# Which expert's weights are held beside the ring, how many chunks are fetched ahead, and the order of the last products

## The diff under test

The stash grows from six chunks to eight, so that the whole gate and up weights of place 10 are in it; a slab of its own (HOLD) and a third part of BIG hold the two more. What lay in that part of BIG (the router's weights, logits, gates, ranks, biases) moves to spent parts of the constants' table and to other slabs; the router's weights are loaded earlier, the experts' biases later. The four late chunks are now the gate weights of place 30 (HELD) instead of 21; they are issued in place 22, behind its gate chunks. At the end the last down product goes into `bank_up`, with one chunk ahead of the combine of place 30 and three behind it, and the last turned weights go into a copy of their own. In the last norm VectorE computes the mean of the first half, which ScalarE did. The scratch for GpSimd's DMA descriptors shrinks.

```diff
-STASH = 6
+STASH = 8
...
-AFTER_DOUBLE = 2 * PART + DOUBLE * ITEM_CHUNKS
-LATE = range(AFTER_DOUBLE, AFTER_DOUBLE + 4)
+HELD = EXPERTS - 2
+LATE = range(2 * PART + (HELD - 1) * ITEM_CHUNKS, 2 * PART + (HELD - 1) * ITEM_CHUNKS + 4)
...
+        HOLD = sb("held_slab", [P, DC, T])
...
-        stash = [flat(s, i, DC) for s, i in ((M, 0), (VX, 0), (KX, 0), (BIG, 0), (PT, 0), (BIG, DC))]
-
-        late_slab = [stash[3], stash[5], stash[2], stash[4]]
+        stash = [flat(s, i, DC) for s, i in ((HOLD, 0), (M, 0), (VX, 0), (KX, 0), (BIG, 0), (PT, 0),
+                                             (BIG, DC), (BIG, 2 * DC))]
+
+        late_slab = stash[3:7]
...
             for i, at in enumerate(STASHED):
-                if i == 0:
+                if i == 1:
                     full(sp, "qn2")
-                elif i == 1:
+                elif i == 2:
                     sp.wait_ge(s_rot, 7)
-                elif i == 2:
+                elif i == 3:
                     sp.wait_ge(s_scored, 2 * LHEADS)
-                elif i == 4:
+                elif i == 5:
                     full(sp, f"ao{LHEADS - 1}")
...
-            def load_place(place, now, before):
+            def load_place(place, now, before, held=None):
...
-                        if at in STASHED:
-                            continue
-                        if at in LATE:
-                            sp.wait_ge(s_chunk, STASHED.stop)
-                            for c in (2 * p, 2 * p + 1):
-                                load_one(late_slab[c], w, e, c, late_here[c])
-                        else:
+                        if at not in STASHED and at not in LATE:
                             pair_at(at, w, e, p)
+                    if held is not None and part == 0:
+                        sp.wait_ge(s_chunk, STASHED.stop)
+                        for c in range(len(LATE)):
+                            load_one(late_slab[c], gate_w, held, c, late_here[c])
...
-            load_places(AHEAD + 2, DOUBLE + 1, STASH)
-            for place in (DOUBLE + 1, DOUBLE + 2):
+            load_places(AHEAD + 2, DOUBLE + 2, STASH)
+            load_place(DOUBLE + 2, ordered(DOUBLE + 2), ordered(DOUBLE + 1), ordered(HELD))
+            load_places(DOUBLE + 3, HELD, STASH)
+            for place in (HELD, HELD + 1):
                 load_place(place, ordered(place), ordered(place - 1))
-            load_places(DOUBLE + 3, EXPERTS, BESIDE)
...
             pool.dma_start(DFT[:, 5, :], fourier_w_in).then_inc(s_in["dft"], 16)
+            pool.dma_start(router_w, router_w_in).then_inc(s_in["wr"], 16)
+            pool.dma_start(router_b, router_b_in.partition_broadcast(P)).then_inc(s_in["wr"], 16)
...
-            full(pool, f"ao{LHEADS - 1}")
-            pool.dma_start(b_gate, b_gate_in).then_inc(s_in["moe_tables"], 16)
-            pool.dma_start(b_up, b_up_in).then_inc(s_in["moe_tables"], 16)
-            pool.dma_start(router_w, router_w_in).then_inc(s_in["wr"], 16)
-            pool.dma_start(router_b, router_b_in.partition_broadcast(P)).then_inc(s_in["wr"], 16)
             full(pool, "w2o3")
             pool.dma_start(b_down, b_down_in).then_inc(s_in["moe_tables"], 16)
             pool.wait_ge(s_lg, 2)
+            pool.dma_start(b_gate, b_gate_in).then_inc(s_in["moe_bias"], 16)
+            pool.dma_start(b_up, b_up_in).then_inc(s_in["moe_bias"], 16)
+            pool.wait_ge(s_chunk, 2 * PART + 1)
             pool.dma_start(out_gain, rows[1].partition_broadcast(P)).then_inc(s_in["out_gain"], 16)
...
-            last = EXPERTS - 1
-            pe.wait_ge(s_gtev, last)
             pe.wait_ge(s_weighted, EXPERTS)
             turn_weights()
             pe.wait_ge(s_ea, EXPERTS)
-            expert_product(bank_down, activated(0), range(4), EXPERT_CHUNKS - PART, None)
-            combine(EXPERTS)
+            expert_product(bank_up, activated(0), range(1), EXPERT_CHUNKS - PART, None)
+            combine(EXPERTS - 1)
+            expert_product(bank_up, activated(0), range(1, 4), EXPERT_CHUNKS - PART, None)
+            combine(EXPERTS, GT_last)
...
-            down(EXPERT_CHUNKS)
+            down(EXPERT_CHUNKS, bank_up)
...
-                    if i == 0:
-                        mean_base(70 + 2 * t, 84 + t)
+                act.wait_ge(s_out_base, t + 1)
...
+            dve.wait_ge(s_in["moe_bias"], 32)
             gate_side(0, expert_at(0))
...
-                   dynamic_dma_scratch_size=8192)
+                   dynamic_dma_scratch_size=2048)
```

More of the change, by code:

```diff
@@ L64 @@
 assert RING == ITEM_CHUNKS and DOUBLE % 2 == 0 and AHEAD % 2 == 0 and OPENING < AHEAD < DOUBLE - 2
+assert HELD % 2 == 0 and DOUBLE + 2 < HELD
 def ring_turn(at):
@@ L135 @@
 TABLE = {}
-for _name, _n in (("causal", 384), ("ident", 128), ("blocks", 128), ("turn1", 128),
-                  ("turn2", 128), ("cos1", 256), ("sin1", 256), ("inverse", 64), ("iota", 128),
+for _name, _n in (("causal", 384), ("blocks", 128), ("turn1", 128), ("cos1", 256), ("sin1", 256),
+                  ("ident", 128), ("turn2", 128), ("inverse", 64), ("iota", 128),
                   ("before", 128), ("fold", EXPERTS), ("slots", 128), ("natural", PLACES), ("swap", PLACES)):
     TABLE[_name] = (sum(n for _, n in TABLE.values()), _n)
+SPENT_N = TABLE["ident"][0]
 TABLE_N = sum(n for _, n in TABLE.values())
@@ L241, in build_program @@
         flat = lambda s, i, n=2: s[:, i:i + n, :].rearrange("p a n -> p (a n)")
-        mix_gain, out_gain = flat(MIX2, 4, 4), flat(SQ, 4, 4)
+        mix_gain, out_gain = flat(MIX2, 4, 4), flat(MIX, 0, 4)
         junk = [flat(MIX2, 0), flat(MIX2, 2)]
@@ L250, in build_program @@
         table_e = flat(MIX, 4).rearrange("p (i e) -> p i e", i=16)
[L251 to L256, removed]
-        shift_e, shift_wide, shift_row = ctx_rstd[:, 160:161], ctx_rstd[:, 0:128], ctx_rstd[:, 128:160]
-        router_w = BIG[:, 19, :].rearrange("p (c e) -> p c e", c=DC)
@@ L259, in build_program @@
-        PICK = BIG[:, 20, :].rearrange("p (t s) -> p t s", t=2)
-        PICKG = BIG[:, 21, :].rearrange("p (t s) -> p t s", t=2)
-        stash = [flat(s, i, DC) for s, i in ((M, 0), (VX, 0), (KX, 0), (BIG, 0), (PT, 0), (BIG, DC))]
-        late_slab = [stash[3], stash[5], stash[2], stash[4]]
+        GT, GT_last = MIX[:, 6, :], MIX[:, 7, :]
+        b_gate = SQ[:, 5, :].rearrange("p (e c) -> p e c", c=DC)
+        b_up = SQ[:, 6, :].rearrange("p (e c) -> p e c", c=DC)
+        gates_t = SQ[0:EXPERTS, 7, :]
@@ new lines, in build_program, with reused @@
+        logits_e = SQ[:, 0, :]
+        PICKG = SQ[:, 4, :].rearrange("p (t s) -> p t s", t=2)
+        spent = iter(range(SPENT_N))
+        def reused(n):
+            at = next(spent)
+            for _ in range(n - 1):
+                next(spent)
+            return tab[:, at:at + n]
+        PICK = reused(T).rearrange("p (t s) -> p t s", t=2)
+        router_w = reused(T).rearrange("p (c e) -> p c e", c=DC)
+        router_g = reused(T).rearrange("p (c e) -> p c e", c=DC)
+        logits = reused(64).rearrange("p (t e) -> p t e", t=2)
@@ new lines, in build_program @@
+        router_b = reused(32)
+        spare = router_b
+        picked = reused(64).rearrange("p (t e) -> p t e", t=2)
+        rank = reused(64).rearrange("p (t e) -> p t e", t=2)
+        counts, blocks_e, blocks_sum = reused(32), reused(32), reused(32)
+        extra_f, extra_base = reused(16), reused(16)
+        top_v = reused(16).rearrange("p (t k) -> p t k", t=2)
+        top_f = reused(16).rearrange("p (t k) -> p t k", t=2)
+        gates = ctx_rstd[:, 164:228].rearrange("p (t e) -> p t e", t=2)
@@ L266, in build_program @@
+        top_x = ctx_rstd[:, 228:244].rearrange("p (t k) -> p t k", t=2)
+        extra_rank = ctx_rstd[:, 244:246]
+        shift_e, shift_wide, shift_row = ctx_rstd[:, 160:161], ctx_rstd[:, 0:128], ctx_rstd[:, 128:160]
+        stash = [flat(s, i, DC) for s, i in ((HOLD, 0), (M, 0), (VX, 0), (KX, 0), (BIG, 0), (PT, 0),
+                                             (BIG, DC), (BIG, 2 * DC))]
+        late_slab = stash[3:7]
         wide_gate_n, wide_gate_f = flat(M, 0, 4), flat(M, 4, 4)
@@ L269, in build_program @@
         wide_down_n = wide_up_n
[L270 to L286, removed]
         bank = [stack.enter_context(nc.psum_tensor(f"bank{i}", [P, 512], F32)) for i in range(8)]
@@ L307, in build_program @@
         s_in = {n: sem(f"loaded_{n}") for n in
-                ("x0", "x1", "x2", "x3", "mem", "ctx", "tab", "par", "pool", "dft", "moe_tables", "wr",
+                ("x0", "x1", "x2", "x3", "mem", "ctx", "tab", "par", "pool", "dft", "moe_tables", "moe_bias", "wr",
                  "mix_gain", "out_gain")}
@@ L371, in build_program @@
         s_mix_sq = sem("mix_squares_summed")
+        s_out_base = sem("out_mean_of_first_half")
         s_out_sq = sem("out_squares_summed")
@@ L615, in _ @@
             pool.wait_ge(s_in["wr"], 32)
-            pool.wait_ge(s_in["moe_tables"], 48)
+            pool.wait_ge(s_in["moe_tables"], 16)
```

(30 more changed lines are left out.)

## The program it belongs to

```python
def moe(h, w_router, b_router, w_gate, b_gate, w_up, b_up, w_down, b_down):
    T, D = h.shape                                  # 256, 1024
    logits = jnp.dot(h, w_router, preferred_element_type=jnp.float32) + b_router.astype(jnp.float32)
    top_logit, top_idx = lax.top_k(logits, TOP_K)   # 4 of 32 experts
    gates = jax.nn.softmax(top_logit, axis=-1)
...
    def expert_block(args):
        xb, e = args
        g = jnp.minimum(xb @ w_gate[e] + b_gate[e], SWIGLU_LIMIT)
        u = jnp.clip(xb @ w_up[e] + b_up[e], -SWIGLU_LIMIT, SWIGLU_LIMIT)
        act = g * jax.nn.sigmoid(SWIGLU_ALPHA * g) * (u + 1)
        return act @ w_down[e] + b_down[e]
...
    x = x + g2 * rms_norm(yx, norm_ffn_post[l])     # yx is the result of moe
```

## The kernel as it stood

| what | value |
|---|---|
| time, median of 3 runs | 1604.13 us |
| time of the profiled execution | 1604.53 us |
| its span | 1602.6 us |
| PE busy | 1542.3 us (96%) |
| DVE, ACT busy | 405.5 us, 300.8 us |
| moved by DMA | 513.38 MB, mean 320 GB/s |
| granted TensorE clock, mean | 0.996 of full speed |
| chain that ended last | PE 75%, DMA 19%, DVE 3%, ACT 1% |

### Its profile

One profiled execution on the slowest core, in us unless ns is written; L12 is line 12 of the kernel. 1 busy time (PEld: TensorE's weight loads), 2 busy tenths in 40 slices (PEclk: granted clock), 3 DMA queues, 4 the chain that ended last, 5 costly groups with the idle time before them and its releaser, 6 DMA issues.

```text
span 1602.6 us, 18708 instructions
## 1 busy us (share of the span) xinstructions
PE 1542.3 (96%) x7234; PEld 848.6 (53%) x7234; DVE 405.5 (25%) x862; ACT 300.8 (19%) x618; POOL 9.1 (1%) x19
## 2 busy tenths in 40 slices
PE   9999999999999999999999899999989999999997
PEld 8666767888888755533333233333324433333332
DVE  1574244222223223531211111111211211121112
ACT  2223131111112233410111011101101111110111
POOL 0000000000000000000000000000000000000000
PEclk9999999999999999999999999999999999999999
DMA  9623786644433225499999999999999989999996
GB/s 386 253 106 119 283 334 201 273 158 158 153 142 124 106 86 200 181 389 427 429 428 429 428 429 426 429 428 429 427 429 426 427 339 429 427 430 427 430 427 266
DMA packets 45188, 513.38 MB, mean 320 GB/s; under 512 B 5152, under 2 KB 5296, under 8 KB 7120
## 3 DMA queue, kind: packets, MB, share of 16 engines
q1 hardware_dynamic: 43920, 507.69, 77.1%
q0 software_dynamic: 1216, 4.96, 0.9%
HBM read 511.58 MB, written 1.06 MB: 320 GB/s over the span
## 4 chain that ended last, share of the span: by engine, by line
PE 75%; DMA 19%; DVE 3%; ACT 1%; issue 1%; POOL 0%; DVEq 0%; SPq 0%; ACTq 0%
PE bank L1226 27%; PE bank L652 12%; DMA ring<-in_gate_w 11%; PE bank L901 9%; DMA ring<-in_up_w 5%; PE bank L910 5%; DMA ring<-in_down_w 3%; PE bank L1194 3%; PE bank L1318 3%; PE bank L1258 2%; PE bank L761 2%; PE bank L1243 1%; PE bank L1089 1%; PE bank L690 1%; PE bank L717 1%; DVE squares L1952 1%
## 5 line engine op out<-in xcount | busy, mean ns | idle before, releaser
L1226 PE MATMUL bank<-ring,probs_slab 128*64 128x512 f32 x2896 | 654.3, 599 | 31.4 <-DMA ring<-in_gate_w 16.1
L1226 PEld LDWEIGHTS bank<-ring,probs_slab 128*64 128x64 f32 x2896 | 198.5, 137 | 418.8 <-issue 373.1
L901 PE MATMUL bank<-normed,ring 128*128 128x256 f32 x704 | 153.7, 379 | 0.0
L901 PEld LDWEIGHTS bank<-normed,ring 128*128 128x128 f32 x704 | 133.7, 190 | 19.0 <-issue 0.8
L2300 DVE TENSOR_TENSOR normed<-bank,big_slab 128x512 f32<-128x512 f32 x31 | 21.4, 692 | 431.4 <-PE bank L1243 431.4
L652 PE MATMUL bank<-normed,ring 128*128 128x256 f32 x448 | 98.5, 380 | 0.8 <-ACT normed L1460 0.8
L652 PEld LDWEIGHTS bank<-normed,ring 128*128 128x128 f32 x448 | 84.2, 190 | 15.1 <-issue 2.8
L2088 DVE SCALAR_TENSOR_TENSOR big_slab<-bank,par,big_slab 128x255 f32<-128x255 f32 x88 | 42.4, 482 | 166.3 <-ACT big_slab L1599 158.7
L910 PE MATMUL bank<-big_slab,ring 128*128 128x256 f32 x352 | 77.6, 379 | 0.0
L910 PEld LDWEIGHTS bank<-big_slab,ring 128*128 128x128 f32 x352 | 66.9, 190 | 9.1
L1258 PE MATMUL bank<-squares,mixed_slab 64*128 64x512 f32 x248 | 61.6, 615 | 4.9 <-ACT squares L1765 4.9
(11 more groups left out here) (331 smaller groups left out, 1179.2 us busy)
## 6 DMA issues: line engine op xcount, KB each, us to landing
ring<-in_up_w SPq DMA_DIRECT2D x63, 2048.0 KB, 23.2
ring<-in_down_w SPq DMA_DIRECT2D x63, 2048.0 KB, 22.3
ring<-in_gate_w SPq DMA_DIRECT2D x60, 2048.0 KB, 22.6
ring<-in_front_w SPq DMA_DIRECT2D x97, 1024.0 KB, 6.8
big_slab<-in_gate_w SPq DMA_DIRECT2D x3, 1024.0 KB, 24.2
cross_keys_slab<-in_gate_w SPq DMA_DIRECT2D x2, 1024.0 KB, 16.6
ring<-in_down_w SPq DMA_DIRECT2D x2, 1024.0 KB, 25.2
residual<-in_x SPq DMA_DIRECT2D x4, 256.0 KB, 5.5
```

Source lines behind the costliest of these rows:

```text
L901: mm = pe.matmul(bank[bank_at][:, half * T:(half + 1) * T], w[:, (half * DC + k) * P:(half * DC + k + 1) * P], H[:, k, :], start=(k == 0), ...
L1226: mm = pe.matmul(to[half * SLOTS:(half + 1) * SLOTS, :], tokens(k), weights[:, i * D + half * HALF:i * D + (half + 1) * HALF], start=(k == ...
```

## Measured

New time over old: 0.9951, so close to no change.

The changed kernel takes 1595.83 us (median of 5 runs, 1594.85 to 1597.2); the kernel before took 1605.28 us (median of 5) on the same chip. The ratio is 0.9951, 95% interval 0.994 to 0.9962, that is 7.9 us (6.1 to 9.6) of 1605.28. The profiled execution has a span of 1593.1 us, 9.5 us less than before; at 1594.86 us it is one of the quicker of the five, some 1 us under their median, while the profiled execution of the kernel before (1604.53 us) is a typical one.

A forecast was written before the change was run, and what follows sets the result against it. The expert-weight stream at 427 to 429 GB/s was taken as the bound, with TensorE a little quicker and waiting; 4.9 + 2.6 + 0.8 + 0.4 + 2.0 = 10.7 us gave 1593.4 us, predicted as 1593.5 us, range 1587.5 to 1599.5.

The forecast's parts named there:

- two more chunks fetched ahead: Before the expert-weight stream: two chunks fetched in idle DMA time take 2 x 2.45 = 4.9 us out, all reaching the end.
- late chunks held for the last place but one: Behind the double expert: 7.4 us gained in the queue, but only 2.6 us of later DMA waits gained at the end.
- router's weights loaded early: At the router, ahead of everything: early weights remove TensorE's wait of 1.98 us, gaining 2.0 us.
- last down product in its own bank: At the end: the last down product starts without the 0.7 us wait for the eviction, gaining 0.8 us.
- mean taken over by VectorE: In the tail: VectorE takes the mean from ScalarE, gaining 0.4 us.
- catching up: Place 29 gets data 2.4 us later; TensorE spends the waits of the window from 1510 us (4.1 us idle) recovering.
- the hole that remains: In the queue behind the double expert: about 1 us expected to remain of 8.4 us of transfer lost.
- The first half of the risk named for the other side: At the first expert: smaller descriptor scratch or later biases hold up VectorE; whole risk ends near 1609 us, slower 0.04.
- The second half: Late chunks starve places 23 to 29 by more than the sum gives; whole risk ends near 1609 us, slower 0.04.

## Looking back

### Why the direction was right, and which terms were off

The forecast was 10.7 us less, from five terms. Measured: 1595.83 us, 8.4 us under the median before of 17 runs (1604.25) and 9.5 us under that of 5 (1605.28). The ratio of the two kernels gives 7.9 us. So the sum was 1.2 to 2.8 us too large.

The main cause is that the stream of expert weights, which runs at 428 GB/s from 700 us on and which TensorE waits for, has less to do and starts earlier; it did not come mainly from the order of the late chunks or of the last products. Fetching two more chunks into the idle time ahead of it is the largest part: with six chunks ahead instead of eight the kernel took 1599.65 instead of 1595.83 us, and the double expert started 4.25 us later.

Term by term, forecast against what undoing it alone showed at like clocks, that is, with the spans of two kernels compared as if the clock had fallen in both (the mean: the tail of the kernel after against that before):

| part | forecast | measured at the end |
|---|---|---|
| two more chunks fetched ahead | 4.9 | 3.9 |
| late chunks held for the last place but one | 2.6 | 2.6 |
| router's weights loaded early | 2.0 | 1.9 |
| last down product in its own bank | 0.8 | 0.6 |
| mean taken over by VectorE | 0.4 | -0.1 |
| sum | 10.7 | 8.9 |

- The first term, two more chunks fetched ahead, was too large: 4.9 us forecast, 3.9 us measured (3.4 to 4.3 us, by how the clock is counted). It took two chunks at 2.45 us as pure gain and overlooked what the stash does to the ring: while TensorE uses eight chunks that don't lie in the ring, it releases no slot. SyncE then issued nothing from 939.1 to 959.39 us, and the queue lost 1.7 us between 940 and 1000 us (416 GB/s instead of 428); with six chunks ahead it lost 0.1 us there. So a longer stash pays back part of itself when it is used. How much is not fixed: other traces with eight chunks lost 0.6 to 1.8 us, and with six chunks the later hole behind the double expert was 3.2 us instead of 2.0. That this loss is just what is missing from the 4.9 us is therefore argued and not shown.
- The late chunks, now the gate weights of the last place but one, were argued rightly in kind. In the queue they closed a hole of 7.7 us to 1.6 us. At the end they brought the 2.6 us that were forecast, but partly by luck. The four chunks (9.8 us of stream) come ahead of places 23 to 29, which so get their data later: place 28's last half started 3.5 us later than with the late chunks at place 21 and the same clock drop, where 2.4 us was forecast. From there to the last half of place 30 TensorE gained 5.1 us, close to the 5.0 us of the forecast (2.4 us of catching up and 2.6 us behind it), since it works through the last two places without one wait for DMA; it, not the stream, ends the kernel. What made good the missing 1 us was a wait of 0.96 us in the last down product that the forecast did not list. Of the 4.1 us idle from 1510 to 1540 us that it named as room for catching up, 0.7 us was a wait for ScalarE and not for DMA. And the hole that remains was put at 1 us and measured 1.6 us in one trace and 2.0 us in the other.
- TensorE's wait for the router's weights: forecast as 2.0 us from its 1.98 us, and it came back as 1.92 us when the weights were loaded late again; the end moved by 1.9 us.
- The new order of the last down product: forecast 0.8 us, measured 0.6 us from that product to the last combine. TensorE's wait of 0.7 us for the eviction (ScalarE's copy of a finished product out of its bank) went away; the rest of the 0.8 us was a guess on seams.
- Giving VectorE the mean that ScalarE computed in the last norm, forecast as 0.4 us, was the step that failed outright. From the start of the last combine to the end of the last VectorE instruction the kernel before took 7.88 us and the one after 8.01 us, and so did every run that kept this change (8.01 to 8.02 us): ScalarE saves one small instruction of 0.3 us but now waits for VectorE, which ends the tail anyway; that chain gained an instruction of 0.15 us in each half. The account of the tail is read from the traces; no run had the mean alone.
- The first half of the risk named for the other side, that the later biases or the smaller descriptor scratch hold up VectorE at the first expert, did not come: its first instruction there starts at 684.30 us before and at 682.29 us after, 2.0 us sooner as at the router, and the biases, issued at 662.16 and 662.73 us, had landed some 3 us after their issue. The second half, that the late chunks starve the places ahead of their use by more than the sum gives, came in a small way: 3.5 us instead of 2.4, which TensorE then caught up.

The two profiled executions differ by 9.5 us in span. Of this 0.9 us is the clock, and the 8.6 us left compare with the sum of 8.9 us; each is uncertain by about 1 us. TensorE's granted clock fell to 0.50 (1.2 GHz) for up to 7 us at about 690 us in five of the six traces, and stayed at 2.4 GHz in the changed kernel's. It cost 3.3 us of TensorE there and 0.9 us at the end by one pair of traces: a queue that comes later into the hole at 955 us loses less in it. Kernels with and without the 2 us wait at the router showed the drop, and four of the five executions of the changed kernel have the mean clock (0.996 to 0.997) of those with the drop, so it is not put down to the change. The page "TensorE: Matmul & The Clock Gate" of the Trainium skill, part 1, says that the activity window behind the clock is free-running, and that the same kernel therefore has a different number of slow matmuls from run to run; traces of one and the same program up to 1565 us agree, one with the drop and one without.

By the bytes moved since the start (349.5 against 346.6 MB at 1200 us, at 428 GB/s) the queue is 6.8 us ahead, and TensorE is 7.3 us ahead at the double expert; the 0.5 us between the two is not settled.

### What to carry to other kernels

Where a stream sets the pace, what counts is bytes taken out of it and holes in it, but only up to the last place where the consumer still waits for it: find that place in both traces before a gain in the queue is counted as a gain in time. Chunks held beside a ring lengthen the lead, and are paid for twice: by the places that come between their load and their use, and by the ring slots that nobody releases while they are used. A term worth less than a microsecond at the end of a kernel should be followed through the chain that ends last, since relieving an engine that then waits for the busier one brings nothing.

### What the runs showed that was not expected

- TensorE had an idle gap of 0.86 us between 682 and 686 us in all six traces and was busy behind it. In five of them its clock then fell to the lower level at nearly the same point, some microseconds later, for 3.4 to 6.8 us; in the sixth it did not. A drop of 6.8 us moved the end by 0.9 us.
- One core alone read HBM at 427 to 429 GB/s for about 880 us on end. The page "DMA: Bandwidth & Descriptors" of the Trainium skill, section on bandwidth, gives 435 GB/s as the ceiling of the ports, and these rows stay under it. It also gives about 358 GB/s for each core when both cores of an HBM domain stream, and in one place as what binds a transfer from HBM; these rows of a single core exceed that, and the measurement decides.
